# Merge products inside attention's block, narrower diagonal scores, and separate parts for one tile of the output projection

### Which function is being tuned?

```python
z = h @ w_in                                  # S = 2048, D_MODEL = 1024
y_a = forgetting_attention(q, k, v, log_f)    # 8 heads of 64, causal, 512 wide
y_b = multiscale_pool(...)                    # 512 wide
y_c = spatial_gating(...)                     # 512 wide
merged = (gates[:, :, 0] * (y_a @ w_branch[0])
          + gates[:, :, 1] * (y_b @ w_branch[1])
          + gates[:, :, 2] * (y_c @ w_branch[2]))
x = x + merged @ w_out
x = x + hierarchical_moe(rms_norm(x, g_ffn), ...)   # 32 experts of 256, top 2
```

### What does the change do?

In attention, a score product of the second key block of a diagonal step leaves out the first 128 queries, which the mask covers (from step 2 on). After the last step, TensorE computes the first four groups of the merge (feature 0, chunk 0, all three branches; feature 1, chunk 0, first branch). For that the PSUM banks are shared by both blocks, the inputs of chunk 0 of all three branches and of chunk 1 of one branch are loaded in attention, and their splits, and that of the first weight tile, stand among attention's last steps on ScalarE and VectorE; GpSimd splits the second weight tile instead of the first. In the output projection the first `w_out` piece is split between the first two tiles, and the third tile has buffers of its own for its parts, so that GpSimd no longer waits for the first products.

```diff
 score(t), TensorE:
+                    first = left + (u * P if diag and t >= 2 else 0)
-                    queries = slice(c * CH + left, (c + 1) * CH)
+                    queries = slice(c * CH + first, (c + 1) * CH)
...
-                        reach = (u + 1) * P
+                        reach = (u + 1) * P - (first - left)
 attend, TensorE, after the steps:
+            for q in range(4):
+                u, j = divmod(q, N_BR)
+                b = ORDER[j]
+                pe.wait_ge(ahead["w_split"], u + 1)
+                pe.wait_ge(ahead["y_low"], j + 1)
+                if q == 0:
+                    pe.wait_ge(reduced, PIECES)
+                    pe.wait_ge(row_set, CHUNKS)
+                if q == 2:
+                    pe.wait_ge(o_copied, CHUNKS - 1)
+                if q == 3:
+                    pe.wait_ge(exped, STEPS)
+                views = (ahead[n][0, b][:, :].rearrange("p (k s) -> p k s", k=BR_K) for n in ("y_hi", "y_lo"))
+                branch_products(nc, ahead["w_hi"][u], ahead["w_lo"][u], *views, ahead["ps"][q], b).then_inc(ahead["product"], 1)
 attend, DMA queue:
-                    for j in range(2):
+                    for c, b in ((0, 1), (0, 2), (1, 1)):
+                        load_early(c, b)
...
+                if t == STEPS - 2:
+                    sp.wait_ge(y_stored[0], 16 * ((CHUNKS - NCH) // 2 + 1))
+                    load_early(0, 0)
 attend, ScalarE:
-                if t == STEPS:
-                    for j in range(2):
-                        act.wait_ge(ahead["y_loaded"][j], 16)
-                        nc.scalar.copy(ahead["y_hi"][j][:, :], ahead["y_lo"][j][:, :].bitcast(F32)).then_inc(ahead["y_high"], 1)
+                if t == STEPS - 13:
+                    act.wait_ge(ahead["w_loaded"][0], 16)
+                    nc.scalar.copy(ahead["w_hi"][0][:, :, :], ahead["raw"][0][:, :, :]).then_inc(ahead["w_split_hi"], 1)
+                if t == STEPS - 10:
+                    early_high(0, 1)
+                if t == STEPS - 7:
+                    early_high(0, 2)
...
+            early_high(0, 0)
 attend, VectorE:
+                if t == STEPS - 11:
+                    dve.wait_ge(ahead["w_split_hi"], 1)
+                    dve.tensor_tensor(ahead["w_lo"][0][:, :, :], ahead["raw"][0][:, :, :], ahead["w_hi"][0][:, :, :],
+                                      ALU.subtract).then_inc(ahead["w_split"], 1)
+                for j, s in enumerate((STEPS - 8, STEPS - 5, STEPS + 4)):
+                    if t == s:
+                        dve.wait_ge(ahead["y_high"], j + 1)
+                        dve.tensor_tensor(ahead["y_lo"][0, ORDER[j]][:, :], ahead["y_lo"][0, ORDER[j]][:, :].bitcast(F32),
+                                          ahead["y_hi"][0, ORDER[j]][:, :], ALU.subtract).then_inc(ahead["y_low"], 1)
...
-                    if n == CHUNKS - 1 and t == last_step(n) + 7:
-                        for j in range(2):
-                            dve.wait_ge(ahead["y_high"], j + 1)
 merge, DMA queue and VectorE:
-            load_y(0, 0)
             load_step_gates(0, 0, 0, 0)
-            load_y(1, 1)
+            load_y(1, 2)
             load_step_gates(1, 1, 1, 0)
-            load_y(1, 2)
+            load_y(1, 0)
             load_w(0, 2, 0)
-            load_y(1, 0)
...
-            low(0, 2)
+            low(1, 0)
             gate_and_add(0, 0)
-            low(1, 0)
             low(1, 1)
+            gate_and_add(0, 1)
             low(1, 2)
-            gate_and_add(0, 1)
 project_out, GpSimd, ScalarE (VectorE likewise):
-            with pool.Fori(1, NT // 2) as i:
+            pool.wait_ge(m_loaded[0], 32)
+            pool.wait_ge(m_low, 2)
+            pool.tensor_tensor(m_third[0][:, :, :], m_raw[0][:, :, :], ones_col[:, 0:1, None].broadcast_to([P, KD, P]), ALU.mult).then_inc(m_high, 1)
+            pool.wait_ge(m_high, 3)
+            pool.tensor_tensor(m_third[1][:, :, :], m_raw[0][:, :, :], m_third[0][:, :, :], ALU.subtract).then_inc(m_low, 1)
+            split(3, 1)
+            with pool.Fori(2, NT // 2) as i:
...
-            for b in range(2):
-                act.wait_ge(m_loaded[b], 16)
-                nc.scalar.copy(m_hi[b][:, :, :], m_raw[b][:, :, :]).then_inc(m_high, 1)
             for k in range(KD):
+                if k < 2:
+                    act.wait_ge(m_loaded[k], 16)
+                    nc.scalar.copy(m_hi[k][:, :, :], m_raw[k][:, :, :]).then_inc(m_high, 1)
                 act.wait_ge(w_loaded[k], 16)
                 nc.scalar.copy(w_hi[:, k, :], w_raw[k]).then_inc(w_high, 1)
```

More of the change, by code:

```diff
@@ L976, in sem @@
             return ctx.enter_context(nc.semaphore("at_" + name))
-        early = [ahead["y_hi"][0], ahead["y_hi"][1], ahead["y_lo"][0], ahead["y_lo"][1]]
+        early = [ahead[n][0, b] for n in ("y_hi", "y_lo") for b in (1, 2)]
         q_a, q_b, k_a, k_b = ([e, sb(n, [P, S], F32R)] for n, e in zip(("q_a1", "q_b1", "k_a1", "k_b1"), early))
@@ L993, in attend @@
         ident_r = sb("ident_r", [P, P], F32R)
-        st_ps = [ctx.enter_context(nc.psum_tensor(f"at_st{b}", [P, 2, CH], F32)) for b in range(2)]
-        a_ps = [ctx.enter_context(nc.psum_tensor(f"at_a{b}", [P, CH], F32)) for b in range(2)]
-        o_ps = [ctx.enter_context(nc.psum_tensor(f"at_o{b}", [P, CH], F32)) for b in range(2)]
+        st_ps, a_ps = ahead["pair"], ahead["single"][0:2]
+        o_ps = [ahead["single"][2], ctx.enter_context(nc.psum_tensor("at_o1", [P, CH], F32))]
         consts, frames_set, edges_set = sem("consts"), sem("frames_set"), [sem(f"edges_set{b}") for b in range(2)]
@@ L1046, in _ @@
                                    ALU.subtract).then_inc(low, 1)
-            pool.wait_ge(ahead["w_loaded"][0], 16)
-            pool.tensor_tensor(ahead["w_hi"][0][:, :, :], ahead["raw"][0][:, :, :],
+            pool.wait_ge(ahead["w_loaded"][1], 16)
+            pool.wait_ge(ahead["w_split_hi"], 1)
+            pool.wait_ge(ahead["w_split"], 1)
+            pool.tensor_tensor(ahead["w_hi"][1][:, :, :], ahead["raw"][1][:, :, :],
                                ones_col[:, 0:1, None].broadcast_to([P, N_BR * BR_K, P]), ALU.mult).then_inc(ahead["w_split_hi"], 1)
-            pool.wait_ge(ahead["w_split_hi"], 1)
-            pool.tensor_tensor(ahead["w_lo"][0][:, :, :], ahead["raw"][0][:, :, :], ahead["w_hi"][0][:, :, :],
+            pool.wait_ge(ahead["w_split_hi"], 2)
+            pool.tensor_tensor(ahead["w_lo"][1][:, :, :], ahead["raw"][1][:, :, :], ahead["w_hi"][1][:, :, :],
                                ALU.subtract).then_inc(ahead["w_split"], 1)
@@ L1066, in load_sweep, with load_early @@
                 sp.dma_start(k_a[b][HD:HD + 2, cols].bitcast(F32), scratch["cum"][h][:, cols]).then_inc(sweep_loaded[b][c], 16)
+            def load_early(c, b):
+                sp.dma_start(ahead["y_lo"][c, b][:, :].bitcast(F32).rearrange("p (k s) -> p k s", k=BR_K),
+                             scratch["y"][b].rearrange("k p s -> p k s")[:, :, c * CH:(c + 1) * CH]).then_inc(ahead["y_loaded"][c, b], 16)
             def load_low_q(h, c):
@@ L1168, in score @@
                 for u in range(2):
+                    first = left + (u * P if diag and t >= 2 else 0)
                     keys = slice((kt + u) * P, (kt + u + 1) * P)
-                    queries = slice(c * CH + left, (c + 1) * CH)
-                    nc.tensor.matmul(st_ps[t % 2][:, u, left:CH], k_a[b][0:KA, keys], q_a[b][0:KA, queries], start=True, stop=False)
-                    m = nc.tensor.matmul(st_ps[t % 2][:, u, left:CH], k_b[b][:, keys], q_b[b][:, queries], start=False, stop=not diag)
+                    queries = slice(c * CH + first, (c + 1) * CH)
+                    nc.tensor.matmul(st_ps[t % 2][:, u, first:CH], k_a[b][0:KA, keys], q_a[b][0:KA, queries], start=True, stop=False)
+                    m = nc.tensor.matmul(st_ps[t % 2][:, u, first:CH], k_b[b][:, keys], q_b[b][:, queries], start=False, stop=not diag)
                     if diag:
-                        reach = (u + 1) * P
-                        m = nc.tensor.matmul(st_ps[t % 2][:, u, left:left + reach], ident_r[:, :], wide[:, 2 * P - reach:2 * P], start=False, stop=True)
+                        reach = (u + 1) * P - (first - left)
+                        m = nc.tensor.matmul(st_ps[t % 2][:, u, first:first + reach], ident_r[:, :], wide[:, 2 * P - reach:2 * P], start=False, stop=True)
                 m.then_inc(scored, 1)
@@ L1236, in exponent, with early_high @@
                 nc.scalar.activation(probs[t % 2][:, :, left:CH], st_ps[t % 2][:, :, left:CH], ACT.Exp, scale=-1.0).then_inc(exped, 1)
+            def early_high(c, b):
+                act.wait_ge(ahead["y_loaded"][c, b], 16)
+                nc.scalar.copy(ahead["y_hi"][c, b][:, :], ahead["y_lo"][c, b][:, :].bitcast(F32)).then_inc(ahead["y_high"], 1)
             def copy_out(n):
@@ L1349, in sem, with bank, tiles, branch_products @@
         return ctx.enter_context(nc.semaphore("me_" + name))
[L1351 to L1356, removed]
```

(68 more changed lines are left out.)

5 lines of the change are left out of this document (removed).

### Where does the old version spend its time?

The page is one execution under the profiler, slowest core; times in us unless marked ns, Lnnn a source line. Parts: engine busy times, 40 slices in busy tenths (PEclk is TensorE's granted clock), DMA queues, the critical chain, the costliest instruction groups (busy, mean ns, idle before and its releaser), DMA issues. The chain is left out here.

```text
span 2727.0 us, 37343 instructions
## 1 busy us (share of the span) xinstructions
PE 2547.0 (93%) x11986; PEld 2061.1 (76%) x11986; DVE 1464.3 (54%) x1861; ACT 1031.0 (38%) x1404; POOL 977.5 (36%) x564
## 2 busy tenths in 40 slices
PE   7999999999999999979999997999799859999995
PEld 5888877888888888857777775888588747777874
DVE  6379964443000000047777775775344388888894
ACT  6234321211111111126666663000121237888884
POOL 2212221221111122138777775434033224444443
PEclk9999999999999999979999998999899969999998
DMA  6233322111222222143333335776554259898883
GB/s 193 72 99 114 112 85 66 35 55 53 69 73 69 73 69 76 59 107 93 103 88 89 104 99 179 200 216 181 161 185 154 108 219 340 308 295 270 296 285 80
DMA packets 240176, 377.27 MB, mean 138 GB/s; under 512 B 23488, under 2 KB 140224, under 8 KB 231904
## 3 DMA queue, kind: packets, MB, share of 16 engines
q1 hardware_dynamic: 223168, 331.13, 37.1%
q0 software_dynamic: 13536, 41.96, 6.1%
q10 hardware_dynamic: 3392, 3.15, 0.6%
HBM read 315.15 MB, written 112.39 MB: 157 GB/s over the span
## 5 line engine op out<-in xcount | busy, mean ns | idle before, releaser
L363 PE MATMUL p_main<-hT_hi,p_w_hi 128*128 128x512 f32 x1504 | 595.4, 396 | 0.0
L363 PE MATMUL p_main<-hT_hi,p_w_lo 128*128 128x512 f32 x1504 | 585.9, 390 | 0.0
L363 PE MATMUL p_main<-hT_lo,p_w_hi 128*128 128x512 f32 x1504 | 585.5, 389 | 0.0
L98 POOL TENSOR_TENSOR p_w_hi<-p_w_raw,ones_col 128x1024 fp32r<-128x1024 f32 x49 | 95.0, 1939 | 895.7 <-PE p_main L363 702.1
L1045 POOL TENSOR_TENSOR at_p_lo<-at_probs,at_p_hi 128x1024 fp32r<-128x1024 f32 (+1 forms) x160 | 348.0, 2188 | 102.4 <-ACT at_probs L1236 96.0
L363 PEld LDWEIGHTS p_main<-hT_hi,p_w_hi 128*128 128x128 f32 x1504 | 282.4, 188 | 61.1 <-issue 3.9
L363 PEld LDWEIGHTS p_main<-hT_lo,p_w_hi 128*128 128x128 f32 x1504 | 282.5, 188 | 60.8 <-issue 3.8
L363 PEld LDWEIGHTS p_main<-hT_hi,p_w_lo 128*128 128x128 f32 x1504 | 282.4, 188 | 59.4
L918 DVE COPY p_gate_bias_now<-p_gate_bias 128x1 f32 (+1 forms) x24 | 3.6, 153 | 470.4 <-ACT p_arena L688 470.4
L1289 DVE TENSOR_REDUCE at_least<-at_a 128x1 f32<-128x512 f32 (+2 forms) x320 | 180.7, 602 | 114.4 <-PE at_a L1142 94.0
L2432 DVE TENSOR_TENSOR ex_in_lo<-ex_raw_in,ex_in_hi 128x1024 fp32r<-128x1024 f32 x184 | 216.7, 1220 | 46.5 <-ACT ex_in_hi L2361 46.2
(11 more groups left out here) (320 smaller groups left out, 4937.5 us busy)
## 6 DMA issues: line engine op xcount, KB each, us to landing
ex_raw_in<-in_w_dram SPq DMA_DIRECT2D x92, 1024.0 KB
ex_raw_out<-in_w_dram SPq DMA_DIRECT2D x46, 1024.0 KB
p_w_raw<-in_w_in_dram SPq DMA_DIRECT2D x49, 512.0 KB, 4.6
branch_gates<-p_arena SPq DMA_DIRECT2D x96, 256.0 KB, 2.1
me_gate<-branch_gates SPq DMA_DIRECT2D x32, 768.0 KB, 7.4
me_y_lo<-branch_out SPq DMA_DIRECT2D x12, 1024.0 KB, 10.5
me_w_raw<-in_w_branch_dram SPq DMA_DIRECT2D x16, 768.0 KB, 9.9
p_arena<-in_x_dram SPq DMA_DIRECT2D x16, 512.0 KB, 3.7
```

The lines of the kernel that those rows point to most:

```text
L98: pool.tensor_tensor(hi[:, :, :], raw[:, :, :], ones_col[:, 0:1, None].broadcast_to([P, KD, P]), ALU.mult).then_inc(weights["split_hi"], 1)
L363: m = nc.tensor.matmul(main[c][:, :], w[b][:, k, :], h[:, k, cols], start=(n == 0), stop=(n == 3 * KD - 1))
```

### How long did it take before?

| | us |
|---|---|
| median of 3 runs | 2739.05 |
| profiled execution, its own time | 2728.88 |
| span of its trace | 2727.0 |
| TensorE busy | 2547.0 (93%) |
| VectorE busy | 1464.3 (54%) |
| ScalarE busy | 1031.0 (38%) |
| GpSimd busy | 977.5 (36%) |

### What did the forecast say?

TensorE was taken to bound attention, except at its end, where GpSimd and ScalarE have little slack. 9 + 8.5 + 2 + 5 - 4 = 20.5 us off 2739.05 gave 2718.5 us, between 2706 and 2731.

### What happened to the run time?

The kernel needs nearly the same time, 0.22% less.

The changed kernel takes 2731.11 us (median of 20 runs, 2722.76 to 2738.6) beside 2736.02 us of the kernel before (20 runs): a ratio of 0.9978, with a 95% interval of 0.9969 to 0.9988. It is faster, but by 5 to 6 us and not by 20.5.

What follows compares the result with a forecast made beforehand.

Steps and rivals of the forecast that it cites:

- the clock: Stretch after the block edge, run at a granted clock of 0.82: with the gap filled, 2 of 3.3 us come back.
- Third saving: Output projection: shorter waits for the first low part of its weights and for the third tile's parts, 2 + 3 = 5 us.
- Cost: Attention's last steps: one weight cast, two 1 MB casts and three subtractions stretch the tail, charged at 4 us.
- a way to the slower side: Attention's tail: held-up exponentials and GpSimd low parts add 25 us, ending near 2748 us; slower given 0.04.
- Second saving: Block edge before the merge: four groups, 10.8 us, fill TensorE's 13.5 us idle; 8.5 us stay after some waits.
- First saving: Attention's diagonal steps, second key block: 128 columns fewer in three products, 0.165 us over 62 steps, counted as 9 us.

### Why was the prediction wrong?

The change was forecast to take 20.5 us off, to 2718.5 us, between 2706 and 2731. It takes 5 to 6 us off (a ratio of 0.9978, 0.9969 to 0.9988).

**The main cause.** All that was gained, as far as the runs can tell, comes from the output projection: with that part alone in the kernel before, the ratio was 0.9981 (0.9970 to 0.9991), and with attention's and the merge's part alone 1.0000 (0.9988 to 1.0011). The early products and narrower scores do save, but what feeds the early products takes it back: attention's end, read from GpSimd's low part (of the probabilities) of the same step near 1603 us to its last one, grew by 9.1 us (from 47.0 to 56.1 us), the block edge behind it by 2.4 us, and the merge's start gained waits. By the traces of the two kernels, stretch by stretch:

| term of the forecast | forecast, us saved | traces, us saved |
|---|---|---|
| narrower scores | 9 | 3.5 |
| four groups moved into the edge, and the clock | 8.5 + 2 | 7.2 |
| a longer block edge | none | -2.4 |
| attention's stretched tail | -4 | -9.1 |
| output projection | 5 | 6.0 |
| sum | 20.5 | 5.2 |

**Third saving, 5 us in the output projection: right.** TensorE's first wait there fell from 15.1 to 12.2 us and the third tile's 3.1 us went, 6.0 us together, and the part alone measured 0.19%, 5.2 us (2.5 to 8.2 by its interval).

**Cost, 4 us of stretched tail for splits and casts among the last steps: this step failed.** It was 9.1 us, and 2.4 us more at the block edge. The forecast gave no working for the 4 us; it named slower low parts on GpSimd only as a way to the slower side, and did not name the queue. Of the 9.1 us, 5.4 are longer low parts on GpSimd and 3.7 are idle time there. Each part went with its cause, and both together:

- The early rows' splits (two casts on ScalarE, two subtractions on VectorE). Cut to one column, with everything else kept, they left GpSimd's low parts at 41.2 us, as before the change, instead of 46.6, and attention's end took 50.8 us instead of 56.1. The engine that they hurt was GpSimd, whose low parts the last steps wait for: a low part beside one of these subtractions took 4.39 or 4.66 us instead of 2.4.
- The early loads. One 1 MB row more in the queue put the sums of a finished chunk behind it; VectorE, which inverts these before its next reduction, waited 5.6 us instead of 2.8, and TensorE 3.7 us instead of 1.0 for the reduction, and then ran at a granted clock of 0.64 for some 5 us. With three of five transfers (2.5 MB) issued 24 steps earlier that wait went, and the stretch took 52.2 us. That run also took away ScalarE's wait of 1.8 us for a weight tile; the trace has TensorE's wait end later. The prediction looked only at what the loads bring and not at what stands behind them in the queue.

With three transfers earlier and the two rows' splits cut the stretch took 46.4 us, less than the 47.0 us of the kernel before.

**Second saving, 8.5 us from four groups moved into the edge, and 2 us from the clock: mis-sized.** The groups do run there, and TensorE's idle time right at the edge falls from 13.5 to 0.5 us. But the merge behind the edge is shorter by 7.2 us and not by 10.5. Its first gates landed just before VectorE's first use of them at 1682.22 us, asked for at 1674.98 us, and TensorE waited for bank and rows for 7.1 us in its second chunk (2.1, 3.3 and 1.7 us), against 2.8 us at the merge's start before; the forecast had allowed some 2 us. The granted clock of the 18 us behind the edge rose only from 0.82 to 0.91.

And the edge was taken as fixed, but grew by 2.4 us. The four groups, priced at 10.8 us, took 15.6 us there (1659.13 to 1674.70 us): TensorE stood 2.55 us for the subtraction of the third early row (attention's own output, loaded last) and then ran at a granted clock of 0.62 for some 4 us. The block ended with these groups, and the last store was done 1.1 us before. That store was late by the same subtraction, which took 5.5 us from 1661.77 us on and stands on VectorE ahead of the last inversion: it accounts for 1.5 of the 2.4 us. No run took that subtraction out; this rests on the order of the rows.

**First saving, 9 us from narrower scores: mis-sized.** I took 0.055 us for every 128 columns left out, 0.165 us a step. That price held for the two score products of a full diagonal step, where 512 queries become 384 (0.52 to 0.40 us). It did not hold for the mask product and the sweep's product behind it, which together took 0.30 us before and 0.29 after, nor for a narrow step, where 256 queries become 128: its scores fell by 0.06 us, and the products behind rose by 0.04. So a full step gained 0.13 us and a narrow one 0.02. In a narrow step 128-column products still start 0.11 us apart, and so do their weight loads. The Trainium skill's page "TensorE: Matmul & The Clock Gate", section "LDWEIGHTS (loading the stationary operand)", puts a weight load at its columns over 1.2, in ns; by that figure 128 columns come to an estimate of 107 ns. The trace agrees with it, but no run here changed the weights' width alone.

From attention's first product to the low part near 1603 us lie 56 of the 62 steps, and 28 x 0.13 + 28 x 0.02 makes 4.2 us. There five traces with narrow scores took 416.2 us on average (414.5 to 417.8) and two with wide ones 420.3 us (420.2 and 420.4): 4.1 us.

### What carries over to other kernels?

Work that is pulled ahead into another engine's idle time brings its loads and splits with it; price these where they land, and ask of each queue and each in-order engine what stands behind them, since a load of 128 KB behind 4.5 MB instead of 3.5 MB made TensorE wait 2.7 us more here. Loads that have no data to wait for belong far ahead of the stretch that is short of slack: issuing 2.5 MB of them 24 steps earlier took 3.9 us off attention's end. That work fits a gap by its price does not mean that it runs there in that time: the four groups, priced at 10.8 us for a gap of 13.5, took 15.6 us, as they stood for a split on the way. A product narrowed to the 128 columns of its weights gained less here than its columns say: a full and a narrow diagonal step together saved 0.15 us and not 0.33.

### What did the runs show of the hardware?

VectorE's subtractions and GpSimd's low parts wait for each other for whole instructions. The same subtraction, cut to one column, of two early rows (VectorE's timeline, in the changed kernel with these two splits cut):

```profile
1631.21 0.08 DVE L1365 TENSOR_TENSOR me_y_lo<-me_y_lo,me_y_hi 128x1 fp32r<-128x1 f32 x1
...
1634.41 2.23 DVE L1365 TENSOR_TENSOR me_y_lo<-me_y_lo,me_y_hi 128x1 fp32r<-128x1 f32 x1
```

0.08 us in a gap of GpSimd, 2.23 us while it was busy: a subtraction of 128 numbers took nearly as long as one of GpSimd's low parts (2.4 us). And a low part beside a full subtraction, in the changed kernel, first GpSimd, then VectorE:

```profile
1635.52 4.39 POOL L1044 TENSOR_TENSOR at_p_lo<-at_probs,at_p_hi 128x1024 fp32r<-128x1024 f32 x1
```

```profile
1634.41 3.29 DVE L1363 TENSOR_TENSOR me_y_lo<-me_y_lo,me_y_hi 128x2048 fp32r<-128x2048 f32 x1
```

Alone this subtraction took 2.29 us (in the merge, at 1676.94 us) and a low part 2.39 us. The subtraction began at 1634.41 us, and GpSimd's instruction before ended at 1635.5 us; 1.1 us of waiting and 2.2 us of work make its 3.29 us. Its end at 1637.7 us plus 2.2 us is where the low part ended. The Trainium skill's page "SBUF — State Buffer", section "Who interferes with whom", states that a VectorE instruction with two inputs in SBUF contends with a GpSimd instruction that reads SBUF, and that the pair of ports that they share is an exclusive lock. These rows agree. So this subtraction on VectorE cost GpSimd about its whole length.
